# Eight sample rows on four column tiles of TensorE, in the projection and in the routing of a decoder layer

## The diff under test

The sample tile's matmuls are no longer one range of columns after another. Four ranges are issued in turn for each chunk of the contraction, and each writes its 8 rows at another partition of PSUM (0, 32, 64, 96), which puts it on another group of 32 columns of the array. In `project` a function for the sample tile alone does this with keys/values, queries and both halves of the channels, then with the gates and two halves of z. The channels thus come out as rows and are copied to SBUF and turned in eight small transposes; z comes before the turned heads. In `route` the output projection and the shared expert's two matmuls of tile 8 go in four ranges of 256 or 128 columns; as their results lie at four partition offsets, VectorE first copies them to one place, and then adds or multiplies as before. The prompt tiles are unchanged.

```diff
+            def side_by_side(streams, done):
+                for c in range(DC):
+                    for j, (out, c0, n) in enumerate(streams):
+                        mm = nc.tensor.matmul(out, hT[:, c, 0:NS], columns(c0, n)[:, c], start=(c == 0), stop=(c == DC - 1))
+                        if c == DC - 1 and done[j] is not None:
+                            mm.then_inc(done[j], 1)
...
+            def sample_tile():
...
+                side_by_side(((pKV[0:NS, :], C_KV, 512), (pQ[32:32 + NS, :], C_Q, 512), (pX[64:64 + NS, 0], C_X, 512),
+                              (pX[96:96 + NS, 1], C_X + 512, 512)), (kv_done, q_done, None, xbc_done))
+                pe.wait_ge(wg_out, t + 1)
+                pe.wait_ge(z_out, t + 1)
+                side_by_side(((pW[0:NS, 0:WG], C_WG, WG), (pZ[32:32 + NS, 0:256], C_Z, 256),
+                              (pZ[64:64 + NS, 256:512], C_Z + 256, 256)), (wg_done, None, z_done))
+                pe.wait_ge(xbc_rows_ready, 1)
+                for c in range(DC):
+                    last = nc.tensor.transpose(pX[:, 0, c * NS:(c + 1) * NS], xbc_rows[:, c * P:(c + 1) * P], k.ident[0:NS, 0:NS])
+                last.then_inc(xbc_turned, 1)
+                pe.wait_ge(q_out, t + 2)
+                pe.wait_ge(roped, t + 1)
+                pe.wait_ge(kv_out, t + 1)
...
-            tile(NT, NS)
+            sample_tile()
...
+            act.wait_ge(xbc_done, t + 1)
+            nc.scalar.copy(xbc_rows[:, 0:512], pX[64:64 + NS, 0])
+            nc.scalar.copy(xbc_rows[:, 512:D], pX[96:96 + NS, 1])
+            act.drain().then_inc(xbc_rows_ready, 1)
+            act.wait_ge(z_done, t + 1)
+            act.wait_ge(z_stored, t * 16 + 16)
+            nc.scalar.activation(zst[0:NS, 0:256], pZ[32:32 + NS, 0:256], ACT.Silu)
+            nc.scalar.activation(zst[0:NS, 256:512], pZ[64:64 + NS, 256:512], ACT.Silu)
+            act.drain().then_inc(z_out, 1)
+            convolved(t - 1)
+            act.wait_ge(xbc_turned, 1)
+            nc.scalar.copy(k.xbcS[:], pX[:, 0, 0:DC * NS].rearrange("p (c r) -> p c r", r=NS)).then_inc(xbc_out, 1)
...
+        def quarter(bank, j):
+            return bank[32 * j:32 * j + NS, j // 2, (j % 2) * 256:(j % 2 + 1) * 256]
+        def of_sample(j):
+            return pT[32 * j:32 * j + NS, NT % 2, j * P:(j + 1) * P]
...
+                if t == NT:
                     for c in range(DC):
-                        mm = nc.tensor.matmul(pO[0:R, n], mT[:, c, 0:R], k.w_out[:, c, n * 512:(n + 1) * 512],
-                                              start=(c == 0), stop=(c == DC - 1))
+                        for j in range(4):
+                            mm = nc.tensor.matmul(quarter(pO, j), mT[:, c, 0:R], k.w_out[:, c, j * 256:(j + 1) * 256],
+                                                  start=(c == 0), stop=(c == DC - 1))
...
+                if t == NT:
+                    for j in range(4):
+                        nc.vector.tensor_copy(x[:, j * 256:(j + 1) * 256], quarter(pO, j))
+                    v.drain()
+                nc.vector.scalar_tensor_tensor(out=x, in0=xr[0:R], scalar=ALPHA,
+                                               in1=x if t == NT else pO[0:R].rearrange("p a b -> p (a b)"),
                                                op0=ALU.mult, op1=ALU.add)
```

More of the change, by code:

```diff
@@ L120, in project @@
         conv_ready, conv_taken = sem("conv_ready"), sem("conv_taken")
+        xbc_rows_ready, xbc_turned = sem("xbc_rows_ready"), sem("xbc_turned")
         conv = k.kcT_s
+        xbc_rows = xin[0:NS, :]
         block = ctx.enter_context(nc.Block())
@@ L202, in rotate, with evacuate @@
                 nc.vector.tensor_tensor(dst[:, :, 0:2 * RH], rt[0:R, 0:n, :], rt2[0:R, 0:n, :], ALU.add)
-            def evacuate(t, R):
+            def evacuate(t, R, q_at=0):
                 v.wait_ge(kv_done, t + 1)
@@ L209, in evacuate @@
                 v.wait_ge(q_done, t + 1)
-                nc.vector.tensor_copy(st[0:R, 512:1024], pQ[0:R, :]).then_inc(qr_out, 1)
+                nc.vector.tensor_copy(st[0:R, 512:1024], pQ[q_at:q_at + R, :]).then_inc(qr_out, 1)
                 v.wait_ge(wg_done, t + 1)
@@ L247, in _ @@
             convolve(NT - 1)
-            evacuate(NT, NS)
+            evacuate(NT, NS, q_at=32)
         @block.gpsimd
@@ L320, in tile, with columns @@
                 rows(pZ, C_Z, 512).then_inc(z_done, 1)
+            def side_by_side(streams, done):
[4 more added lines that the diff above has]
+                            mm.then_inc(done[j], 1)
+            def columns(c0, n):
+                if C_WG <= c0 < C_Z:
+                    return w_wg
+                return w[:, :, c0:c0 + n] if c0 < C_WG else w[:, :, c0 - WG:c0 - WG + n]
@@ new lines, in sample_tile @@
+            def sample_tile():
+                t = NT
+                pe.wait_ge(xn_ready, t + 1)
+                pe.wait_ge(heads_out, t + 1)
+                for c in range(DC):
+                    last = nc.tensor.transpose(pT[:, c // 4, (c % 4) * P:(c % 4) * P + NS],
+                                               xn[0:NS, c * P:(c + 1) * P], k.ident[0:NS, 0:NS])
+                last.then_inc(hT_in_psum, 1)
+                pe.wait_ge(hT_ready, t + 1)
+                pe.wait_ge(qr_out, t + 1)
+                pe.wait_ge(q_out, t + 1)
+                pe.wait_ge(xbc_out, t + 1)
+                side_by_side(((pKV[0:NS, :], C_KV, 512), (pQ[32:32 + NS, :], C_Q, 512), (pX[64:64 + NS, 0], C_X, 512),
[5 more added lines that the diff above has]
+                pe.wait_ge(xbc_rows_ready, 1)
+                for c in range(DC):
+                    last = nc.tensor.transpose(pX[:, 0, c * NS:(c + 1) * NS], xbc_rows[:, c * P:(c + 1) * P], k.ident[0:NS, 0:NS])
[3 more added lines that the diff above has]
+                pe.wait_ge(kv_out, t + 1)
+                for c in range(4):
+                    nc.tensor.transpose(pT[:, 0, c * P:c * P + NS], st[0:NS, c * P:(c + 1) * P], k.ident[0:NS, 0:NS])
+                for c in range(4):
+                    nc.tensor.transpose(pT[:, 1, c * P:c * P + NS], st[0:NS, 512 + c * P:512 + (c + 1) * P], k.ident[0:NS, 0:NS])
+                nc.tensor.transpose(pKV[:, 0:NS], st[0:NS, 1280:1408], k.ident[0:NS, 0:NS])
+                nc.tensor.transpose(pKV[:, P:P + NS], st[0:NS, 1536:1664], k.ident[0:NS, 0:NS]).then_inc(heads_in_psum, 1)
@@ L353, in tile @@
                 turned = pT[:, 1, :].rearrange("p (c r) -> p c r", r=P)[:, :, 0:R]
[L354 to L357, removed]
+                nc.scalar.activation(k.qrT[:, :, at], turned, ACT.Copy, scale=-SCALE)
                 nc.scalar.copy(k.kselT[:, at], pKV[:, 0:R])
@@ L366, in _ @@
                 tile(t, P, k.xbcT[:, :, bass.ds(t * P + 3, P)])
-            tile(NT, NS, k.xbcS[:, :, :])
+            t = NT
+            act.wait_ge(hT_in_psum, t + 2)
+            for i in range(2):
+                last = nc.scalar.copy(hT[:, i * 4:i * 4 + 4, 0:NS], pT[:, i, :].rearrange("p (c r) -> p c r", r=P)[:, :, 0:NS])
+            last.then_inc(hT_ready, 1)
+            act.wait_ge(qr_out, t + 2)
+            nc.scalar.copy(st[0:NS, 0:512], pQ[32:32 + NS, :]).then_inc(q_out, 1)
+            act.wait_ge(xbc_done, t + 1)
[10 more added lines that the diff above has]
+            nc.scalar.copy(k.xbcS[:], pX[:, 0, 0:DC * NS].rearrange("p (c r) -> p c r", r=NS)).then_inc(xbc_out, 1)
+            act.wait_ge(heads_in_psum, t + 2)
+            at = bass.ds(t * P, NS)
+            nc.scalar.copy(k.qT[:, :, at], pT[:, 0, :].rearrange("p (c r) -> p c r", r=P)[:, :, 0:NS])
+            nc.scalar.copy(k.qrT[:, :, at], pT[:, 1, :].rearrange("p (c r) -> p c r", r=P)[:, :, 0:NS])
+            nc.scalar.copy(k.kselT[:, at], pKV[:, 0:NS])
+            nc.scalar.copy(k.kwinT[:, at], pKV[:, P:P + NS]).then_inc(heads_out, 1)
 def alloc_kept(nc, ctx, k):
@@ L2017, in project_mix @@
                     pe.wait_ge(in_used, t)
-                for n in range(2):
+                if t == NT:
                     for c in range(DC):
-                        mm = nc.tensor.matmul(pO[0:R, n], mT[:, c, 0:R], k.w_out[:, c, n * 512:(n + 1) * 512],
-                                              start=(c == 0), stop=(c == DC - 1))
+                        for j in range(4):
+                            mm = nc.tensor.matmul(quarter(pO, j), mT[:, c, 0:R], k.w_out[:, c, j * 256:(j + 1) * 256],
+                                                  start=(c == 0), stop=(c == DC - 1))
+                else:
+                    for n in range(2):
+                        for c in range(DC):
+                            mm = nc.tensor.matmul(pO[0:R, n], mT[:, c, 0:R], k.w_out[:, c, n * 512:(n + 1) * 512],
+                                                  start=(c == 0), stop=(c == DC - 1))
                 mm.then_inc(proj_done, 1)
@@ L2044, in gate_up @@
                 for c in range(DC):
-                    mm = nc.tensor.matmul(pT[0:R, t % 2], xT[:, t, c, 0:R], sgu[:, c], start=(c == 0), stop=(c == DC - 1))
```

(49 more changed lines are left out.)

## The program it belongs to

```
z, xbc, dt, q, kc, vc, ks, vs, kw, vw, g = in_proj_split(hs, w_in[l])      # hs: 8 rows, w_in: 1024 x 2848
...                                                                        # state-space mixer and sparse attention
mix = jnp.einsum('btf,fd->btd', jnp.concatenate([y_ssd, y_nsa], -1), w_out[l])
hs = layer_norm(DEEPNORM_ALPHA * hs + mix, ln1_g[l], ln1_b[l])
tok = jnp.concatenate([hp.reshape(n_prompt, D_MODEL), hs.reshape(bs * ts, D_MODEL)], 0)
f = moe_ffn(tok, ...)      # routing to 64 experts, and the shared one:

def swiglu(x, wg, wu, wd):
    return jnp.dot(jax.nn.silu(jnp.dot(x, wg)) * jnp.dot(x, wu), wd)
```

## Baseline

| | |
|---|---|
| median of 3 runs | 2387.2 us (2386.06 to 2387.29) |
| the profiled execution, its own time | 2390.57 us |
| its span in the trace | 2388.9 us |
| TensorE busy with matmuls | 2157.0 us (90%) |
| TensorE loading weights | 1571.2 us (66%) |
| VectorE busy | 793.4 us (33%) |
| ScalarE busy | 453.1 us (19%) |
| mean granted clock of TensorE | 0.932 of full speed |

### Its profile

The page is one execution under the profiler, slowest core; times in us unless marked ns, Lnnn a source line. Parts: engine busy times, 40 slices in busy tenths (PEclk is TensorE's granted clock), DMA queues, the critical chain, the costliest instruction groups (busy, mean ns, idle before and its releaser), DMA issues. The chain is left out here.

```text
span 2388.9 us, 37062 instructions
## 1 busy us (share of the span) xinstructions
PE 2157.0 (90%) x11587; PEld 1571.2 (66%) x11587; DVE 793.4 (33%) x2159; ACT 453.1 (19%) x1037; POOL 353.9 (15%) x423
## 2 busy tenths in 40 slices
PE   7999999888999879998869989699999999999980
PEld 5676675658999835766535535277777777777760
DVE  3434431570000056664226668311111111111115
ACT  1111110330000036663201100011111111111111
POOL 0000000113222012111000000012222222222211
PEclk9999997886999869998979999899999999999995
DMA  6111000527888440002232200389999999999974
GB/s 252 50 35 50 30 26 10 180 71 243 288 285 288 105 118 10 10 6 98 124 118 97 72 10 36 126 312 352 350 353 353 358 360 353 350 353 358 351 241 168
DMA packets 183737, 439.09 MB, mean 184 GB/s; under 512 B 49836, under 2 KB 119413, under 8 KB 157209
## 3 DMA queue, kind: packets, MB, share of 16 engines
q1 hardware_dynamic: 129968, 327.48, 36.9%
q0 software_dynamic: 26016, 85.16, 13.8%
q10 hardware_dynamic: 27648, 25.18, 3.3%
HBM read 383.02 MB, written 69.78 MB: 190 GB/s over the span
## 5 line engine op out<-in xcount | busy, mean ns | idle before, releaser
L2537 PE MATMUL e_pG<-e_gate,e_xT 128*128 128x256 f32 x1072 | 244.8, 382 | 1.1 <-ACT e_xT L2577 1.1
L2537 PE MATMUL e_pG<-e_up,e_xT 128*128 128x256 f32 x1072 | 242.3, 379 | 0.0
L2551 PE MATMUL e_pY<-e_down,e_hT 128*128 128x512 f32 x536 | 241.2, 593 | 0.5 <-ACT e_hT L2594 0.5
L966 PE MATMUL ph<-pages,weight_room 128*128 128x128 f32 x2048 | 232.2, 276 | 0.0
L966 PEld LDWEIGHTS ph<-pages,weight_room 128*128 128x128 f32 x2048 | 230.6, 193 | 0.7 <-issue 0.2
L2537 PEld LDWEIGHTS e_pG<-e_up,e_xT 128*128 128x128 f32 x1072 | 203.7, 190 | 27.7
L2537 PEld LDWEIGHTS e_pG<-e_gate,e_xT 128*128 128x128 f32 x1072 | 200.5, 192 | 26.5 <-ACT e_xT L2577 1.6
L2491 POOL DMA_INDIRECT s_acc<-e_y,add_rows x67 | 106.4, 1588 | 572.7 <-ACT e_y L2611 567.4
L2623 DVE TENSOR_TENSOR e_h<-e_silu,e_pG 128x256 f32<-128x256 f32 x67 | 28.2, 421 | 436.2 <-ACT e_silu L2590 436.2
L2551 PEld LDWEIGHTS e_pY<-e_down,e_hT 128*128 128x128 f32 x536 | 96.9, 191 | 96.9 <-issue 96.8
L302 PEld LDWEIGHTS pX<-weight_room,w_in_sb 128*128 128x128 f32 x1152 | 138.1, 202 | 2.0 <-DMA w_in_sb<-i_w_in 0.8
(11 more groups left out here) (513 smaller groups left out, 2872.1 us busy)
## 6 DMA issues: line engine op xcount, KB each, us to landing
e_gate<-i_exp_gate SPq DMA_DIRECT2D x67, 1024.0 KB, 6.8
e_up<-i_exp_up SPq DMA_DIRECT2D x67, 1024.0 KB, 8.8
e_down<-i_exp_down SPq DMA_DIRECT2D x67, 1024.0 KB, 8.1
pages<-i_cache_kv_cmp ACTq DMA_DIRECT2D x192, 128.0 KB, 6.2
pages<-i_cache_kv_cmp SPq DMA_DIRECT2D x192, 128.0 KB, 5.8
pages<-i_cache_kv_cmp POOLq DMA_DIRECT2D x128, 128.0 KB, 5.8
w_in_sb<-i_w_in SPq DMA_DIRECT2D x3, 2048.0 KB, 19.1
weight_room<-i_x SPq DMA_DIRECT2D x8, 512.0 KB
```

The costliest lines, as they stand in the source:

```text
L966: mm = nc.tensor.matmul(ph[h][:, kv * P:kv * P + n], w1[:, kv, c], moving(c, kv), start=(c == 0), stop=(c == EC - 1))
L2537: mm = nc.tensor.matmul(pG[u][:, at:at + FE], xT[u][:, c], w[u][:, c], start=(c == 0), stop=(c == DC - 1))
L2551: mm = nc.tensor.matmul(pY[u][:, h], hT[u][:, f], wd[u][:, f, h * 512:(h + 1) * 512], start=(f == 0), stop=(f == 1))
```

## Timing with the edit

Faster: a run takes 1.5% less time than it did.

The kernel takes 2349.06 us (median of 4 runs, 2347.86 to 2352.51) against 2386.63 before: 37.6 us less, a ratio of 0.9846 with a 95% interval of 0.9829 to 0.9863.

The account below looks back on a forecast made before the run. TensorE was taken to bound the kernel where the change acts. The projection's 37 us (29 if only two tiles overlap) and routing's 6 gave 35 to 43 less: likeliest 2347 us, range 2337 to 2360.

Parts of the forecast that it names:

- the main step: Projection, sample tile: with four column tiles overlapping, the next stage starts at 376, not 413.3, 37 us less.
- Do column tiles overlap, and four as well as two?: Projection: four overlapping tiles need one 7.03 us stretch, 3.9 for gates and z; if only two overlap, 29 us less.
- The end of the stage: Projection, after the wide passes: about 5.5 us of copies, rotations, small transposes and stores, partly new.
- The routing: Routing stage: 6 us less; the sample tile's projection falls from 13.90 us to 3.5 to 7.
- the four added copies: Routing, VectorE: the added copies need about 1.6 us, against 3.11 us of waiting for the sample tile's projection.
- VectorE's later wait for the last tile's scores: Routing: the last tile's turn and scores move up in TensorE's order, and this 6.34 us wait goes.
- The rest of the stage: Routing, shared expert's sample tile beside VectorE's one-hots: its copies and its faster last matmul cancel.
- The sum: Whole kernel: 35 to 43 us less, likeliest 2347 us, leaving some room between two and four tiles overlapping.
- The slow case: Tiles run one after another at 0.606 us a pass, routing grows by 7: 2400 us; chance of slower 0.03.

## Review

### Why the prediction was right

The time was forecast at 2347 us and measured at 2349.06, and the main step held: the change saves most of its time because the four column tiles of TensorE work on four ranges at once, in a stretch of the projection where nothing else runs. That stretch, from the sample tile's first wide matmul to the start of the next stage, went from 53.74 us to 16.79 in the traces, 36.95 less, and 37 had been forecast. Of this, 26.6 us are the overlap; the other 10.3 are, as far as the windows tell, TensorE's clock, which the forecast had not set apart.

- **Do column tiles overlap, and four as well as two?** Before the change the trace only had two halves of the array, where 24 passes of 128 columns took 1.53 us, 0.064 each; I left room for two or four. It is four: with all ranges put on one column tile and the rest of the new code kept, the same 64 passes took 27.47 us and not 6.87, the stretch 43.42, and the kernel 2376.36 us. Overlap is therefore worth 43.42 - 16.79 = 26.6 us of the 36.95. The Trainium skill, TensorEngine Tiling (Array Packing), section Tiling Modes, Key Properties, says that different tiles can load weights and multiply in parallel; this trace agrees, with four passes started within 0.02 us.
- **A part that was in the sum but not named.** The other 10.3 us come without overlap. Before, the channels had the weights as the stationary operand and 8 rows moving: 128 short passes, 22.69 us. In their first 5 us 45 of them began (the window's 46 has one pass of the gates), at the full granted clock of 2.4 GHz, 0.111 us each; then the clock fell to the 1.2 GHz level (0.51 over the other 17.62 us) and a pass took 0.21. z behind them began at the low level too (0.72 over its range) and took 9.70 us, where an equal range took 7.03 at the full clock. As rows on one column tile the channels take half of 27.47 us, 13.7, and gates and z together 10.84, all at the full clock. At the pace of their first 5 us the 128 short passes would have taken 14.2 us, an estimate from that window, so the new shape of the work is worth little in itself (0.5 us): what it saves is the half clock, about 8.4 us at the channels and 2.7 at z, less 1.4 us for a longer end. That rows keep the clock up is what the kernel on one column tile shows; why the short passes lost it is not shown. The forecast had priced the stretch as a whole, so that its sum was right and its division between the two causes was not given.
- **The end of the stage.** 5.5 us were forecast for the copies, rotations, transposes and stores behind the last wide pass; they took 5.95. The Trainium skill, TensorEngine Tiling (Array Packing), section Performance Considerations, PSUM Bottleneck, warns that behind a TensorE made four times faster the copies out of PSUM may become the bottleneck. The trace agrees in part: the end was 5.95 of 16.79 us, and in it TensorE sat idle for 2.44 us before the turned heads, but that wait was for the rotations more than for copies, and the last 1.9 us were a store on its way.
- **The routing: right in direction, mis-sized.** 6 us were forecast, and the stage lost 3.4 (313.75 to 310.36; 310.35 with the routing changed alone). The output projection of the 8 rows fell from 13.90 to 3.64 us and the four added copies took 1.71, for 1.6 forecast. What failed was the assumption that VectorE's later wait for the last tile's scores, 6.34 us, would go; 4.43 of it stayed. TensorE ran ahead and then idled 4.08 us until VectorE had normalised the tile, and when it started again its granted clock was at the 1.2 GHz level (0.50 over the first 4.6 us). The eight transposes that followed took 1.01 us for 0.66, and the shared expert's matmuls that stand ahead of the last scores 9.83 for 7.13; from the transposes to the scores it took 12.90 us at a mean clock of 0.75, where it had been 9.85 at 1.00 before. These 3.05 us are the larger part of the 4.43, and about what the stage fell short of its 6: the forecast had left out the clock behind the idle time that the change makes. The rest of the stage came out as forecast: from the last tile's scores on it took 128.2 us before and 127.8 after.
- **About 3.5 us were given back, unforeseen.** The compress stage (with the one ahead of it) took 1.7 us more and the attention 1.85 more, though their code is unchanged; the forecast had nothing for this. The cause is not settled; what the traces show of it stands in the last section.
- **The sum.** Of the median's 37.6 us, the traces put 36.95 in the projection and 3.4 in the routing, less 3.5 given back: 36.8. With four tiles the forecast's own terms, 37 and 6, make 43; it took 3 off for the chance that fewer overlap. They all did, and the 3 happened to stand in for part of what the routing fell short (2.6) and what was given back (3.5). That 2347 came within about 2 us is therefore luck in part; that the projection would give 37 was not.
- **The slow case** (tiles one after another at z's low pace, 2400 us) did not come: with all ranges on one column tile the wide passes ran at full clock, and the kernel was 9 us faster than before.

### What to carry to other kernels

Where a float32 matmul has few rows on its output side (8 here, no other number was tried) and there is nothing beside it to fill the array, spread the columns over four column tiles by writing at PSUM partitions 0, 32, 64 and 96; here it cut 27.47 us to 6.87, 4.0 times. Issue the tiles in turn: with one range issued after another, still on four tiles, the stretch took 32.57 us and not 16.79. Look at the clock of a long run of short passes: the same channels took 22.69 us as 128 short passes that lost the full clock and 13.7 as rows that kept it. Before counting a gain off an engine that other work overlaps, follow what it then waits for and at which clock it comes back.

### What the runs showed of the hardware

The issue order is kept with a little slack: with the ranges in sequence on different column tiles, the next range began beside the 13th of 16 passes, 5.16 us after the range before, so that it ran ahead of three passes issued before it; I had expected either hardly any or all of it to overlap.

Some stages whose code is unchanged took longer. In the three kernels with four tiles in the projection (the changed one, the one with the projection alone changed, and the one that issues one range after another), TensorE stopped once in the compress stage, in the middle of a run of equal matmuls. Timeline of TensorE after:

```profile
667.79 9.99 PE L1034 MATMUL ph<-pages,weight_room 128*128 128x128 f32 x88
681.32 14.95 PE L1034 MATMUL ph<-pages,weight_room 128*128 128x128 f32 x117 [3.53 <-issue]
```

It waited there for nothing that the profile shows, 3.53 us (3.9 in the other two), and the granted clock of the 20 us around it was 0.91, for 1.00 before. The same three kernels moved more packets in the queue that loads instructions; the line of the DMA queues after:

```profile
q8 instruction: 60, 0.98, 0.2%
```

It was 60, 59 and 60 packets in them, and 51, 52 and 51 before, with the routing alone and on one column tile, where TensorE did not stop. The additional packets lie at that place: from 300 to 400 us after the start of the ssd stage, the queue moved 10 packets in each of the three, and 0, 0 and 1 in the others, and in each of the three two of them moved in the last 2 us before the stop. That would fit instructions being loaded there, but it does not show that TensorE waited for them. It was not tried, for instance by padding the program, and the three kernels also reach that stage earlier. Their attention stage was 1.4 to 1.9 us longer than in the others, with a granted clock in its third 20 us of 0.67, for 0.75; why the clock rose later there is open.
